# Stick-breaking attention in steps of one head pair by up to 512 keys, on row and column tiles of TensorE

**Profiler page.** How to read it: one execution, slowest core, us unless ns; L and a number is a source line. 1 busy time by engine, 2 the same in 40 slices (tenths; PEclk the granted TensorE clock), 3 DMA queues, 4 the chain that set the end, 5 groups by cost and what they waited for, 6 DMA issues and landing times. The chain is left out here.

```text
span 4143.1 us, 61305 instructions
## 1 busy us (share of the span) xinstructions
PE 3547.7 (86%) x20635; PEld 2350.9 (57%) x20636; DVE 1634.5 (39%) x2863; ACT 842.6 (20%) x1731; POOL 806.3 (19%) x741
## 2 busy tenths in 40 slices
PE   5799999999968888867888989899459999999970
PEld 1454444444557777757888988555235555545530
DVE  0121121213046556557888888433401111111126
ACT  0021111111011111113444555322100000000001
POOL 0000000000033333324544444200120000000014
PEclk8679998989969999978999999999779999999995
DMA  7311111100112332220000002133547675975428
GB/s 269 141 34 41 56 43 53 43 38 38 44 48 67 90 91 77 75 64 21 15 10 10 5 10 85 43 117 121 221 162 257 257 278 179 396 291 192 142 78 299
DMA packets 226989, 466.58 MB, mean 113 GB/s; under 512 B 22092, under 2 KB 64740, under 8 KB 225908
## 3 DMA queue, kind: packets, MB, share of 16 engines
q1 hardware_dynamic: 168696, 326.82, 22.9%
q10 hardware_dynamic: 45856, 100.48, 6.5%
q0 software_dynamic: 12384, 38.59, 2.8%
HBM read 354.81 MB, written 111.02 MB: 112 GB/s over the span
## 5 line engine op out<-in xcount | busy, mean ns | idle before, releaser
L569 PE MATMUL p_pm<-hT,w_in 128*128 128x512 f32 (+1 forms) x1600 | 627.9, 560 | 8.3 <-ACT hT L464 5.3
L2231 PE MATMUL e_pgu<-e_wgu,e_xT 128*64 128x256 f32 x5184 | 598.1, 384 | 15.6 <-DMA e_wd<-in_w_down 6.8
L2231 PEld LDWEIGHTS e_pgu<-e_wgu,e_xT 128*64 128x64 f32 x5184 | 368.8, 138 | 243.6 <-issue 74.3
L569 PEld LDWEIGHTS p_pm<-hT,w_in 128*128 128x128 f32 x1600 | 314.7, 221 | 319.8 <-issue 316.4
L1613 DVE TENSOR_TENSOR_SCAN a_prod<-a_keep,a_carry 128x516 f32<-128x516 f32 (+1 forms) x276 | 424.6, 1538 | 34.7 <-issue 29.2
L1701 POOL TENSOR_TENSOR a_A<-a_prod,a_beta 128x512 f32<-128x512 f32 (+1 forms) x276 | 343.7, 1249 | 417.6 <-DVE a_prod L1613 266.6
L1469 PE MATMUL a_z<-keysT,a_QZ 128*128 (+2 forms) x2208 | 330.1, 296 | 40.5 <-DVE a_QZ L1660 39.2
L1469 PEld LDWEIGHTS a_z<-keysT,a_QZ 128*128 128x128 f32 (+1 forms) x2208 | 289.3, 203 | 45.6 <-issue 27.8
L2244 PE MATMUL e_py<-e_wd,e_hT 128*64 128x512 f32 x1296 | 309.7, 598 | 0.0
L1501 PE MATMUL a_acc<-values,a_AT 128*128 (+2 forms) x2208 | 291.7, 278 | 0.0
L1501 PEld LDWEIGHTS a_acc<-values,a_AT 128*128 128x128 f32 (+1 forms) x2208 | 283.8, 201 | 0.5 <-issue 0.2
(11 more groups left out here) (313 smaller groups left out, 4199.1 us busy)
## 6 DMA issues: line engine op xcount, KB each, us to landing
e_wgu<-in_w_gate SPq DMA_DIRECT2D x32, 2048.0 KB, 8.5
e_wgu<-in_w_up SPq DMA_DIRECT2D x32, 2048.0 KB, 15.0
e_wd<-in_w_down SPq DMA_DIRECT2D x32, 2048.0 KB, 16.4
w_ada<-in_w_ada SPq DMA_DIRECT2D x12, 2048.0 KB, 15.6
y_d<-e_y_ ACTq DMA_DIRECT2D x162, 128.0 KB, 3.5
y_d<-d_zero SPq DMA_DIRECT2D x16, 1280.0 KB
w_in<-in_w_in ACTq DMA_DIRECT2D x8, 1796.0 KB, 9.1
conv_d<-conv_out ACTq DMA_DIRECT2D x48, 256.0 KB, 2.0
```

Source lines behind the costliest of these rows:

```text
L569: mm = nc.tensor.matmul(p_mm[j % BANKS][:, 0:n], w[:, k, col:col + P], hT[:, k, 0:n], start=(k == 0), stop=(k == KT - 1))
L2231: mm = nc.tensor.matmul(p_gu[i][t * HB:(t + 1) * HB, 0:2, :], rows, g.w_gu[:, buf, :, k, cols], start=(k == 0), stop=(k == KT - 1))
```

**Timings so far.**

- median of 3 runs: 4143.38 us (4139.52 to 4146.36)
- the profiled execution: 4144.93 us, of which its span is 4143.1 us
- attention, from its first score to its last product: 1825 to 2627 us of the span
- `mixed`: 2633 to 2925 us
- busy in the span: PE 86%, PEld 57%, DVE 39%, ACT 20%, POOL 19%

**Task.**

```
z = einsum('bqhd,bkhd->bhqk', q, k) * 64 ** -0.5
earlier = k_pos[None, :] < q_pos[:, None]
log_keep = where(earlier, log_sigmoid(-z), 0)
log_w = log_sigmoid(z) + cumsum(log_keep, reverse=True) - log_keep
a = where(earlier, exp(log_w), 0)
ob = rms_norm(einsum('bhqk,bkhd->bqhd', a, v), onorm_b)
x = x + gt_m * rms_norm(concat(oa, ob) @ w_out, g_post_mix)
```

**Modification.**

- A step is now one pair of heads (e = 0, 1) by up to 512 keys of one query tile. `chunks_of` cuts the keys of a tile into even parts of 2 to 4 blocks (one block in tile 1). There are 4 x 41 = 164 steps, so 328 scans and 328 products on POOL.
- Scores: one matmul per head, 64 rows deep and up to 512 columns wide, straight from `q_in` and `keysT`; head 0 uses rows 0 to 63, head 1 rows 64 to 127. `QZ` and its copies are gone. The diagonal mask is added on PE by a matmul with the identity, once for each head and tile. `Z` has two buffers for each head.
- The scan starts from 1.0 or from the last column of the part before (`prod` keeps the parts of a tile in one long buffer), so `carry` and its copies are gone; its second operand is a buffer of zeros. `keep`, `beta` and `AT` have two buffers for each head, `A` has one.
- `weigh`: the values are now the stationary operand (64 columns) and `AT` streams, 128 columns. Head 0 writes rows 0 to 63 of `acc`, head 1 rows 64 to 127. The output is thus born transposed.
- The norm: squares on POOL, sums over 64 rows by a matmul with `sel`, power on POOL, roots spread by matmuls with the identity, one DVE instruction for the product. The result goes to `obT_d`.
- `mixed` loads `obT_d` as it is (`mB`, two buffers) and transposes only the 512 DeltaNet columns. Loops of both stages are written out.

The core of the diff:

```diff
-            for h in range(HS):
-                head = a * HS + h
-                mm = nc.tensor.matmul(Z[a][0:n, h, :], QZ[b][:, head, 0:n], KT[:, head // 2, bass.ds(key * P, P)],
+    def score(n):
+        for e in range(2):
+            after(pe, s_beta[e], n - 1)
+        for e in range(2):
+            half = slice(e * DD, (e + 1) * DD)
+            mm = nc.tensor.matmul(Z[n % 2][e][0:rows, 0:width], q_in[tile % 2][half, c, 0:rows],
+                                  KT[half, c, first * P:first * P + width], start=True, stop=(i > 0))
+        if i == 0:
+            for e in range(2):
+                nc.tensor.matmul(Z[n % 2][e][0:rows, width - rows:width], g.ident[0:rows, 0:rows], mask[0:rows, 0:rows], ...
-                mm = nc.tensor.matmul(acc[b][0:n, head, :], AT[a][:, h, 0:n],
-                                      V[:, bass.ds(block(i), 1), head * DD:(head + 1) * DD] ...
+    def weigh(n):
+        for kb, keys in parts:
+            for e in range(2):
+                mm = nc.tensor.matmul(acc[c % 2][e * DD:(e + 1) * DD, 0, 0:rows], V[0:keys, first + kb, head * DD:(head + 1) * DD],
+                                      AT[e][n % 2][0:keys, kb, 0:rows], ...
+    for n in range(STEPS):                      # tensor
+        if n in sums: ... sum_squares(sums[n])
+        if n in spreads: ... spread_roots(spreads[n])
+        if n + 2 < STEPS:
+            score(n + 2)
+        turn_over(n, 0)
+        turn_over(n, 1)
+        if n > 0:
+            weigh(n - 1)
+    def scan(n, e):                             # vector
+        dve.wait_ge(s_keep[e], n + 1)
+        after(dve, s_a[e], n - 1)
+        V3.tensor_tensor_scan(prod[e][0:rows, at:at + width][:, ::-1], keep[e][n % 2][0:rows, 0:width][:, ::-1], zeros[0:rows, 0:width],
+                              prod[e][0:rows, at + width:at + width + 1] if i > 0 else 1.0, ALU.mult, ALU.add)
+    for n in range(STEPS):
+        scan(n, 0)
+        scan(n, 1)
+        if n in sums:
+            mean(sums[n])
+        if n > 0:
+            evict(n - 1)
+        if n in spreads:
+            normalise(spreads[n])
+    for n in range(STEPS):                      # gpsimd
+        weights(n, 0)
+        weights(n, 1)
+        if n in squares:
+            square(squares[n])
+        if n in sums:
+            root(sums[n])
-                    for k in range(KT):                       # mixed
+                    for k in range(KA):
                         tr = nc.tensor.transpose(p_m[:, k, 0:n], m[0:n, k * P:(k + 1) * P], g.ident[0:n, 0:n])
+                        pe.wait_ge(s_mB[turn % 2], 16 * (turn // 2 + 1))
+                        rows = mT[:, k, 0:n] if k < KA else mB[turn % 2][:, k - KA, 0:n]
```

More of the change, by code:

```diff
@@ L1334, in sticks @@
-    s_q, s_qz = g.sem("a_q"), g.sem("a_qz")
+    s_set, s_mask, s_turned, s_ready = g.sem("a_set"), g.sem("a_mask"), g.sem("a_turned"), g.sem("a_ready")
     pair = lambda name: [g.sem(f"a_{name}{a}") for a in range(2)]
[L1336 to L1339, removed]
@@ L1340, in sticks, with chunks_of @@
-    end_pool = g.lines["pool_c"].next_stage(g.T17, ["o_r"])
-    s_out = g.sem("a_out")
+    s_q, s_z, s_beta, s_keep, s_scan, s_a, s_t, s_ev = (pair(n) for n in ("q", "z", "beta", "keep", "scan", "a", "t", "ev"))
+    s_v, s_take, s_sq, s_ss, s_osn, s_pow, s_r, s_ob, s_out = (
+        g.sem("a_" + n) for n in ("v", "take", "sq", "ss", "osn", "pow", "r", "ob", "out"))
+    def chunks_of(tile):
+        if tile == 0:
+            return [(PAST_BLOCK, P + NEW)]
+        blocks = tile
+        parts = -(-blocks * P // WIDE)
+        out, high = [], blocks
+        for i in range(parts):
+            wide_blocks = blocks // parts + (1 if i < blocks % parts else 0)
+            high -= wide_blocks
+            out.append((high, wide_blocks * P))
+        return out
@@ new lines, in sticks, with queries, tokens, pieces @@
+    sums = {last_step(tile + 1, 0) + 3: tile for tile in range(TILES - 1)}
+    spreads = {last_step(tile + 1, 1) + 3: tile for tile in range(TILES - 1)}
+    def queries(tile):
+        return NEW if tile == 0 else P
+    def tokens(tile):
+        return slice(g.SEQ, g.TOK) if tile == 0 else slice((tile - 1) * P, tile * P)
+    def pieces(width):
+        return [(kb, min(P, width - kb * P)) for kb in range(-(-width // P))]
+    def whole_and_rest(width):
+        whole = width // P
+        out = [(P, slice(0, whole))] if whole else []
+        return out + ([(width % P, slice(whole, whole + 1))] if width % P else [])
@@ L1350, in sticks @@
[L1350 to L1403, removed]
+        sel = g.sb("a_sel", [P, 2], at=life)
+        zeros = g.sb("a_zeros", [P, WIDE], at=life)
+        q_in = [g.sb(f"a_qin{b}", [P, PAIRS, P], at=life) for b in range(2)]
@@ new lines, in squash @@
+                def squash(n, e):
+                    tile, c, i, first, width = walk[n]
+                    rows = queries(tile)
+                    z = Z[n % 2][e][0:rows, 0:width]
+                    act.wait_ge(s_z[e], n + 1)
+                    after(act, s_a[e], n - 1)
+                    nc.scalar.activation(keep[e][n % 2][0:rows, 0:width], z, ACT.Sigmoid, scale=-SCALE).then_inc(s_keep[e], 1)
+                    nc.scalar.activation(beta[e][n % 2][0:rows, 0:width], z, ACT.Sigmoid, scale=SCALE).then_inc(s_beta[e], 1)
@@ new lines, in evict, with take @@
+                def evict(n):
+                    tile, c, i, first, width = walk[n]
+                    rows = queries(tile)
+                    act.wait_ge(s_t[0], n + 1)
+                    after(act, s_v, n - 1)
+                    for keys, kbs in whole_and_rest(width):
+                        last = nc.scalar.copy(AT[0][n % 2][0:keys, kbs, 0:rows], TR[0][0:keys, kbs, 0:rows])
+                    last.then_inc(s_ev[0], 1)
+                def take(tile, c):
+                    rows = queries(tile)
+                    act.wait_ge(s_v, last_step(tile, c) + 1)
+                    after(act, s_ob, tile - 1)
+                    nc.scalar.copy(o_raw[tile % 2][:, c, 0:rows], acc[c % 2][:, 0, 0:rows]).then_inc(s_take, 1)
@@ new lines, in evict, with mean @@
+                def evict(n):
+                    tile, c, i, first, width = walk[n]
+                    rows = queries(tile)
+                    dve.wait_ge(s_t[1], n + 1)
+                    after(dve, s_v, n - 1)
+                    for keys, kbs in whole_and_rest(width):
+                        last = V3.tensor_copy(AT[1][n % 2][0:keys, kbs, 0:rows], TR[1][0:keys, kbs, 0:rows])
+                    last.then_inc(s_ev[1], 1)
+                def mean(tile):
+                    rows = queries(tile)
+                    dve.wait_ge(s_ss, tile + 1)
+                    after(dve, s_pow, tile)
+                    V3.tensor_scalar(osn[0:rows], acc[0][0:rows, 0, 0:H], 1.0 / DD, EPS, ALU.mult, ALU.add).then_inc(s_osn, 1)
@@ L1760, in turns @@
         def turns(eng, body):
-            for turn in range(3):
+            for turn in range(g.TILES + 3):
                 body(turn)
-            with eng.Fori(3, g.TILES + 1) as turn:
-                body(turn)
-            body(g.TILES + 1)
-            body(g.TILES + 2)
         def there(turn):
@@ L1787, in load @@
                     sp.dma_start(x[0:n], g.x[1] if grp else g.x[0][at, :]).then_inc(s_x, 16)
-                load(0)
-                with sp.Fori(1, g.TILES + 1) as turn:
+                for turn in range(T17):
                     load(turn)
```

423 lines of the change are left out of this document (187 added, 236 removed).

**Effect.** Faster: a run takes 3.9% less time than it did.

The changed kernel takes 3982.6 us (median of 4 runs, 3978.5 to 3984.4) against 4143.1 (4139.5 to 4146.4): ratio 0.961, 95% interval 0.9595 to 0.9628.

What follows compares the result with a forecast made beforehand. It took the mutual exclusion of scan and product in attention, not PE, as the bound. Attention 612 + 20 + 60 + 35 = 727 us, 75 less; 4144.9 - 75 - 14 + 2 = 4058 us, range 3985 to 4145.

Steps and rivals of the forecast that it cites:

- The bound: In attention, DVE's scan and POOL's product exclude each other; their pairs, not PE, set the pace before and after.
- Ends of tiles: At tile ends in attention: 20 us for squares on POOL plus 60 us for means, powers and final products.
- low bound of 1.2: Lowest price of a tile's end in attention, in us, counting only the DVE instructions: 20 us in all.
- rival 1: Ends of attention's tiles are hidden and only the square counts: attention 672 us, kernel 4003; chance 0.22.
- Cold start: First turns of attention and stretches at a lower clock: 35 us after the change, 51 before.
- the pairs' 612: All pairs of scan and product in attention together: 681 us less 69 of overlap, 612 us.
- 0.21 a hand-over: Overlap in us taken off each attention pair's summed scan and product, from waits in the earlier trace.
- Rival 2: Attention's pairs stay only 0.05 us under the sum of scan and product: attention 780 us, kernel 4111; chance 0.16.
- Rival 3: PE becomes attention's bound, without row-tile overlap and with values at 0.111 us: kernel slower, 4165 us; chance 0.11.
- Low 581 and high 749: PE's work in attention at full clock, in us, depending on whether row and column tiles overlap.
- 0.06 that I took: Pace in us of a value record on PE in attention if column tiles overlap: 137 us for all.
- `mixed`, tail: Fewer transposes and a halved copy save 14 us in `mixed`; the longer tail of attention costs 2 us.

Runs made afterwards that it cites:

- e1: Changed kernel with POOL's product made over only the first half of each step's keys: 3871.3 us, attention 540.8.
- e2: Changed kernel with each transposition of A done twice on PE: 3996.9 us, attention 672.9.
- e5: The kernel before the change, with POOL's product made for two of the four heads of a half only: 4065.1 us, attention 715.6.
- e3: Changed kernel without the normalisation of a tile's output, one DVE instruction of the same size kept: 3960.3 us, attention 624.9.
- e4: Changed kernel with at most 256 keys a step, 584 pairs instead of 328 for the same elements: 4018.5 us, attention 686.1.
- e10: Changed kernel with `mixed` transposing eight blocks of a tile again and ACT copying the full width of mT: 3995.3 us.
- e7: Changed kernel with ACT copying a head pair's finished output one step later: 3989.0 us, attention 656.2.
- e8: Changed kernel with two buffers for each head's A and the zeros as one broadcast SBUF element: 3980.6 us.
- e11: Changed kernel with zeros in one PSUM cell, two buffers for A and output copies a step later, together: 3884.1 us, attention 561.4.
- e6: Changed kernel with the scan's zeros as one PSUM cell read 512 times and scores sharing three PSUM banks: 3952.8 us, attention 628.3.

**Why the prediction was right or wrong.**

**The bound: right.** e1 (half a product, 121 us) and e2 (85 us more on PE, 11 seen) show scan and product, not PE, as what held the changed kernel. Before, PE stood nearly as close: in e5 its 2.22 us a half is the pace, 0.13 under the pair's 2.35.

**Ends of tiles: the step that failed.** Squares and ends were 80 us in the sum, 20 and 60; leaving them out saves 37 (e3). The overlap was wrong: I let means, powers and final products hold up scans and products for 3.5 us a tile, and they cost about 1.1, below my own low bound of 1.2. In the change neither engine of the pair works for only 34 us in all, so these small operations fall mostly where the other engine of the pair has work in hand, which is what rival 1 said. 43 of the 65 us by which attention was missed.

**Cold start and pairs: the other 22, with a split that depends on the count.** Of the 625 us of e3, a scan or product is at work in 609 and neither in 16. By that count the pairs' 612 was right within 3 and the 35 for the cold start 19 too dear.

**The 612 was right by two errors that cancel.** I priced 328 pairs at their fixed parts and slopes, 681, less 0.21 a hand-over: 2.20 us at 512 elements, 1.18 at 256. Where both queues have work, measured are 2.133 and 1.065, 4.17 ns an element with no fixed part, 585 for all (e4). The earlier trace rows had it already: scans that started 0.37 and 0.66 us before the product's end grew by 0.24 and 0.53, so 0.13 us of a start lay under the product each time. But not all pairs run like that. 619 us of scan or product in the change and 609 in e3 are more than 585, by 1 to 3 us in nearly every 50 us of attention, and I had no term for this. Counted from 585 instead, the pairs have 27 us of the miss and the remainder, 661.6 - 585 - 37 = 40, is 5 over the 35; the ends have 43 either way.

So 43 + 22 is the miss of 65 in attention. `mixed` adds 3, stages that the change does not touch some 11 (no cause looked for), and the median lies 4 above the profiled run: 75. Rival 1 named the right mechanism for the ends (672, attention measured 662). Rival 2's price of a pair is out by the earlier trace rows against the 2.14 above. Rival 3 fails with PE 103 us idle and both kinds of tile overlapping.

**PE.** Low 581 and high 749 at full clock; busy after is 559 at 0.94, under the low end. Values are (1.09 - 0.27) / 15 = 0.055 us a record, near the 0.06 that I took. Scores were too dear: in the single records those of the two heads start together and the next two 0.53 us later, so a step of 512 costs 1.06 us where I counted three records, 3 x 0.435 = 1.31. On the rule of the Trainium skill (TensorEngine Tiling (Array Packing), Key Properties) that a change of tiling mode drains PE: after's weight loads idle for 0.17 us at each change:
```profile
2345.21 0.85 PEld L1505 LDWEIGHTS a_acc<-a_AT,values 128*64 128x64 f32 x16 [0.17 <-issue]
2346.24 0.30 PEld L1471 LDWEIGHTS a_z<-keysT,a_qin 64*128 64x128 f32 x4 [0.17 <-issue]
```
That is nearer to the 0.13 of the earlier trace rows than to a record's latency of 0.33; the traces decide for the small price.

**`mixed`, tail: right**, by e10 and the stages.

**What to carry over.**

Where two engines exclude each other, take the pair's price from a stretch where both have work waiting (4.17 ns an element here), add what pairs outside such stretches cost (24 to 34 us here), and count the time in which neither works; that time (172 us, then 34) told what the change was worth, and the totals of single waits (e7, e8) did not. Operations at a loop's end are worth only what they add to that idle time. A wait that costs nothing under one bound can be the next bound (e7 and e8 against e11), so edits that fail alone are tried again once the bound is gone.

**What was not expected of the hardware.**

A scan whose second operand is a single PSUM cell, read 512 times, does not exclude POOL's product: 1.28 us a scan beside 1.26 us a product (single records of e6), against 2.14 for the pair with the zeros in SBUF. The initial value of the scan, one SBUF element a partition, does not count as a second operand there. With the zeros as one SBUF element read 512 times the pair stays at 2.134 (e8). The Trainium skill (SBUF — State Buffer, Who interferes with whom) has a VectorE instruction with two SBUF inputs contend with a GpSimd one that reads SBUF, and one with at most one SBUF input, outside the two-port modes, not; e6 and e8 agree for the scan, which the page does not name.

And two such engines, where both have work waiting, alternate without a fixed part at 512, 384 and 256 elements: 2.133, 1.60 and 1.065 us a pair.
